# Three weight blocks instead of five ahead of the first gathered rows

## The edit

One constant. SyncE issues three blocks, not five, before it waits for the first gathered rows; blocks 3, 4 and 5 follow that wait. Both layers use the constant. The blocks, their order, their slots and all arithmetic are the same.

```
-UNITS, EARLY_UNITS, HEAD_UNITS = 10, 6, 5
+UNITS, EARLY_UNITS, HEAD_UNITS = 10, 6, 3
```

## What the kernel has to compute

```
def expert_block(args):
    xblk, e = args
    hid = jax.nn.silu(xblk @ w_gate[e]) * (xblk @ w_up[e])
    return hid @ w_down[e]
...
for i in range(DEPTH):
    mix = ...
    h = _layer_norm(ALPHA * h + mix, *norms[i][0])
    h = _layer_norm(ALPHA * h + _hier_moe(h, *moes[i]), *norms[i][1])
```

## Where the time went without the edit

| what | value |
|---|---|
| time, median of 3 runs | 2354.85 us (2353.66 to 2357.27) |
| the profiled execution | 2359.76 us, its span 2357.8 us |
| TensorE matmul busy | 2188.0 us, 93% of the span |
| DMA mean over the span | 225 GB/s |
| weight blocks, median from issue to landing | 25.7 (gate), 27.2 (up), 32.2 us (down) |
| the two gathers of 651 to 653 us, and those of 1771 to 1773 us, median from issue to landing | 8.3 and 8.8 us |
| the layers' 76 scatters of rows (also indirect transfers), issue to landing, min/median/max | 2.9/8.1/13.0 us |
| gate loads that TensorE's matmul of line 1884 waited for, both layers together | 8.5 us, 2 times |
| share of the DMA engines, 850 to 950 and 950 to 1050 us | 1.01 and 0.89 |

### Profiler output for the unedited kernel

How to read it: one execution, slowest core, us unless ns; L and a number is a source line. 1 busy time by engine, 2 the same in 40 slices (tenths; PEclk the granted TensorE clock), 3 DMA queues, 4 the chain that set the end, 5 groups by cost and what they waited for, 6 DMA issues and landing times. The chain is left out here.

```text
span 2357.8 us, 33523 instructions
## 1 busy us (share of the span) xinstructions
PE 2188.0 (93%) x13475; PEld 1240.7 (53%) x13475; DVE 766.4 (33%) x1608; ACT 486.0 (21%) x904; POOL 308.5 (13%) x263
## 2 busy tenths in 40 slices
PE   7999999999689999999968999999967999999994
PEld 5787656655454555455434555555544455545541
DVE  7652236652611111111173444442261111111116
ACT  2222236611001001000023444431100100100001
POOL 7253000011011111111030000001101111111102
PEclk9999999999789999999988999999978999999998
DMA  4110002112399999899885111111239999989987
GB/s 159 38 37 1 21 1 72 32 40 70 141 401 418 420 419 418 343 398 410 368 298 165 40 32 29 40 39 37 71 135 395 414 421 418 420 350 393 413 367 306
DMA packets 148199, 529.81 MB, mean 225 GB/s; under 512 B 43874, under 2 KB 66946, under 8 KB 131664
## 3 DMA queue, kind: packets, MB, share of 16 engines
q1 hardware_dynamic: 134608, 493.84, 53.2%
q0 software_dynamic: 13312, 33.84, 3.7%
q10 hardware_dynamic: 128, 0.02, 0.0%
HBM read 499.99 MB, written 39.98 MB: 229 GB/s over the span
## 5 line engine op out<-in xcount | busy, mean ns | idle before, releaser
L1884 PE MATMUL l_main_pgu<-l_w_ring,l_ex_xT 128*64 128x256 f32 (+1 forms) x4992 | 473.5, 385 | 11.8 <-DMA l_w_ring<-in_l_moe_w_gate 8.5
L1884 PEld LDWEIGHTS l_main_pgu<-l_w_ring,l_ex_xT 128*64 128x64 f32 (+1 forms) x4992 | 285.6, 129 | 188.9 <-issue 41.5
L1930 PE MATMUL l_main_py<-l_w_ring,l_ex_hT 128*64 128x512 f32 (+1 forms) x1248 | 231.9, 595 | 1.9 <-DVE l_ex_hT L2002 1.9
L1881 PE MATMUL l_main_pgu<-l_w_ring,l_ex_xT 128*128 128x512 f32 x384 | 170.1, 597 | 1.7 <-DMA l_w_ring<-in_l_moe_w_gate 1.6
L1998 DVE TENSOR_TENSOR l_ex_hid<-l_ex_sil,l_main_pgu 128x256 f32<-128x256 f32 (+1 forms) x76 | 35.2, 463 | 376.0 <-PE l_main_pgu L1884 278.8
L2343 PE MATMUL lru_pr<-h2T,lru_wz 128*128 128x352 f32 (+1 forms) x480 | 144.4, 462 | 10.3 <-ACTq L2398 10.3
L2002 DVE COPY l_ex_hT<-l_main_ph 128x256 f32<-128x256 f32 (+1 forms) x76 | 35.4, 466 | 363.7 <-PE l_main_ph L1905 363.7
L2361 PE MATMUL lru_pg<-h2T,lru_wz 128*128 128x512 f32 x320 | 148.7, 592 | 0.0
L1930 PEld LDWEIGHTS l_main_py<-l_w_ring,l_ex_hT 128*64 128x64 f32 (+1 forms) x1248 | 69.2, 127 | 132.1 <-issue 124.8
L1976 ACT ACTIVATE l_ex_sil<-l_main_pgu 128x256 f32<-128x256 f32 (+1 forms) x76 | 31.7, 417 | 464.9 <-PE l_main_pgu L1884 372.5
L2343 PEld LDWEIGHTS lru_pr<-h2T,lru_wz 128*128 128x128 f32 x480 | 92.6, 193 | 63.1 <-ACTq L2398 10.7
(11 more groups left out here) (462 smaller groups left out, 2719.8 us busy)
## 6 DMA issues: line engine op xcount, KB each, us to landing
l_w_ring<-in_l_moe_w_gate SPq DMA_DIRECT2D x64, 2048.0 KB, 25.7
l_w_ring<-in_l_moe_w_up SPq DMA_DIRECT2D x64, 2048.0 KB, 27.2
l_w_ring<-in_l_moe_w_down SPq DMA_DIRECT2D x64, 2048.0 KB, 32.2
l_y<-expert_rows SPq DMA_DIRECT2D x32, 512.0 KB, 7.7
h_rows<-H SPq DMA_DIRECT2D x24, 512.0 KB, 5.2
lru_wz<-in_l_w_in SPq DMA_DIRECT2D x20, 512.0 KB, 5.1
w_in<-in_l_w_in SPq DMA_DIRECT2D x4, 2048.0 KB, 9.0
H<-h_rows SPq DMA_DIRECT2D x16, 512.0 KB, 9.8
```

Of the source, the lines that this page charges most:

```text
L1881: last = pe.matmul(out[:], x[:, k, :], w[0][:, k, :], start=k == 0, stop=k == KD - 1)
L1884: last = pe.matmul(out[HALF * h + o:HALF * h + o + m, 0:256], x[:, k, it.at + o:it.at + o + m], w[n][:, k, 256 * h:256 * h + 256], start=k ...
L1930: last = pe.matmul(py[b][HALF * h + o:HALF * h + o + m, :], hT[:, c % 2, HALF * (c // 2) + o:HALF * (c // 2) + o + m], ws[n][:, c, 512 * h ...
```

## On the chip

Change in run time: +0.56%.

With three blocks ahead the kernel took 2370.11 us (median of 6, 2365.55 to 2374.08), before 2355.36 us (median of 6, 2353.66 to 2361.36). The ratio is 1.0056 with a 95% interval of 1.0044 to 1.0069, that is 10.4 to 16.3 us slower. The forecast was 2366 us, 2360 to 2373.

What follows compares the result with a forecast made beforehand. The prediction took the weight stream, not TensorE, to bound the kernel: two blocks' 9.9 us less the gather's 3.5 to 5 us gain, about 5.5 us per layer, twice, gave 2354.85 + 11 = 2366 us, range 2360 to 2373.

Steps and rivals of the forecast that it cites:

- The stream binds, not TensorE: From 665 us the DMA engines are full at 420 GB/s; TensorE catches up once per layer, waiting 3.69 and 4.80 us.
- The gather lands 3.5 to 5 us earlier, since it finds empty engines: Three blocks run dry near 647 us, before the gather is issued; rows land near 656, not 660.1; TensorE begins that much earlier.
- The stream is late by 5.5 us per layer, 9.9 us for two blocks less the gather's gain: Two blocks, 4.2 MB, must still move after the gather: 9.9 us at 420 GB/s, less 3.5 to 5 us, about 5.5 us.
- The second item's blocks land shortly before it asks for them: Blocks 3 to 5 land just before the second item needs them, or TensorE waits a little, within slack it loses later anyway.
- The head start is eaten at the wait of 825 us: TensorE's start 3.5 to 5 us earlier is lost at its gate block wait in layer 0, which ends 5.5 us later.
- Nothing behind that wait gives the time back: After the wait of 825 us the 5.5 us delay stays; layer 1 has the same order and the same wait.
- That a wait costs no more than its length: Not stated, implied in the sum: each layer's late wait adds its 5.5 us, with no further term.
- The sum: +11 us: Twice 5.5 us, one delay per layer, on 2354.85 us: 2366 us; slower by over 0.2% was given 0.82.
- The way to the other side: 825 us wait accidental, or stream slack over 6 us: earlier rows count 4 us per layer, 2347 us; faster by over 0.2%: 0.06.

## Afterwards

### Why the prediction held

**The main cause**: the DMA queue runs dry. The kernel lost 14.75 us (2355.36 to 2370.11), most of it because after three blocks nothing more is issued until the gathered rows have landed. From 645 to 660 us of layer 0 the engines moved 3015 KB instead of 6280; 2470 KB, 5.9 us at 420 GB/s, were still missing at 665 us, and the same happens in layer 1 (19 GB/s from 1768 to 1773 us, before 423). That a late stream alone is enough was shown by the kernel with five blocks and one additional, useless block behind them: +11.7 us with TensorE starting as before. That the stream's gap and not the early start does it was shown by four blocks: TensorE starts as early, the gap is nearly closed, and the loss is 2.2 us.

Point by point:

- *The stream binds, not TensorE.* Right. The rows from which the prediction read 420 GB/s begin at 700 us; from 665 to 700 us it was 414. The kernel before waited for weights not once in each layer but once more in layer 0, 1.58 us at 1116.68. With TensorE started some 10 us later in each layer the changed kernel took only 2.3 us more (2373.67 against 2371.38 us, within the uncertainty).
- *The gather lands 3.5 to 5 us earlier, since it finds empty engines.* Right: in layer 0 4.5 us from issue to landing instead of 8.5, so 4.0 us less (layer 1: 4.3 instead of 8.9, 4.6 us less). The Trainium skill says in "DMA: Bandwidth & Descriptors", section "Issuing engines are not separate DMA queues", that transfers issued by ScalarE, SyncE or GpSimd run on the same 16 DMA engines and interleave. The trace agrees: GpSimd's gather took about half the time when SyncE's weights were out of the way.
- *The stream is late by 5.5 us per layer, 9.9 us for two blocks less the gather's gain.* Right in size, though 4.2 MB at 420 GB/s are 10.0 us. The product at which TensorE had waited for weights before was released 4.9 and 6.9 us later in one execution, 6.2 and 5.5 in another; the mean is 5.9 us. The 10.0 us less the measured gains of 4.0 and 4.6 would give 6.0 and 5.4.
- *The second item's blocks land shortly before it asks for them.* Right, narrowly: the second item did not wait, the third did.
- *The head start is eaten at the wait of 825 us.* This step failed. There was hardly slack ahead of that point: TensorE waited 2.18 us at 681.56, and 7.4 us in all up to and with 746.19, where the kernel before had no wait at all. The wait at 746.19 is that of the first large item's gate product (16 products of 128x512). From there on it was already 6.8 us behind (layer 1: 10.2 us), and at 829.46 it got 4.6 us back (layer 1: 5.3 us): 1.8 us because it had less to wait for than before, 2.8 us because the products behind the wait ran at the full clock this time (layer 1: 3.2 and 2.0 us).
- *Nothing behind that wait gives the time back.* Right on the mean only: counted at the last transposition of a layer the delay was 3.1 and 7.0 us in one profile, 7.9 and 5.3 in another, 5.8 us on the mean. In layer 0 the later wait near 1117 us, which the prediction did not count, sets that delay.
- *That a wait costs no more than its length* was taken for granted in the sum, and missed: TensorE's granted clock fell at some of the longer waits. Windows of the changed kernel, layer 0:

```profile
740.00:746.00 6.00, 2.61 (x16) 1.25 (x12) 1.08 (x2) 0.37 (x1) 2.04 (x2) 0.88 1.01 425
746.00:756.00 10.00, 9.81 (x18) 4.18 (x18) 0.00 (x0) 0.04 (x1) 0.00 (x0) 0.73 1.00 413
825.00:832.00 7.00, 5.14 (x38) 2.33 (x35) 0.75 (x1) 0.00 (x0) 1.00 (x1) 1.00 1.02 427
```

and of the kernel before:

```profile
821.00:825.00 4.00, 0.32 (x2) 0.00 (x0) 0.75 (x1) 0.00 (x0) 1.00 (x1) 0.85 1.02 426
825.00:832.00 7.00, 6.99 (x36) 3.90 (x37) 0.14 (x1) 0.38 (x1) 0.00 (x0) 0.60 1.01 428
```

In the kernel before the wait of 3.69 us had the same effect at 825 us: 0.60, and 32 products took 6.45 us, not 3.67. After, the wait there was 1.86 us, the stretch had 1.00 and the products took 3.67. The loss moved from one wait to the other, so in layer 0 it nearly cancels (+2.6, -2.8). In layer 1 of the changed kernel two waits paid it (5.36 for 3.67 us, 9.87 for 7.13: 4.4 us) and one no longer did (5.71 for 3.67: -2.0 us). The Trainium skill describes the same in "TensorE: Matmul & The Clock Gate", section "Part 1: The HAM clock gate (the "warmup" mystery)": the default is the throttled state, and activity releases it. The trace agrees: 0.50 in the kernel before from 655 to 660 us, where TensorE did nothing, and 1.00 from 700 to 750 us, where it was busy throughout.
- *The sum: +11 us.* 11 was forecast, 14.75 and 14.9 were measured, with intervals from 10.4 to 18.6 us: right in direction and range, the middle 4 us low. In the two profiles of the changed kernel the two stages account for 10.1 and 13.2 us. The remaining 2 to 5 us are not attributed, since the kernel before has one trace only, of an execution 4.4 us above its median, and the profile with 10.1 us is of one 4.6 us below its own. Outside the two stages these traces took 1273.6 us before, 1269.3 and 1272.3 us after, with the same instructions.
- *The way to the other side*, the earlier rows counting 4 us per layer, did not come true. It needed slack of over 6 us in the stream, and TensorE already ran into the stream at the third item.

### What to carry to other kernels

A wait that puts a small, urgent transfer ahead of a bulk stream costs the stream every microsecond in which the queue is empty. What counted here is whether the bytes issued before the wait last until the urgent transfer is issued and nearly landed. Here three blocks ran out near 647 us, 4 us before the gather was issued, four just reached it, five nearly covered it, at +14.75, +2.2 and 0 us. Five leave a smaller gap of their own, 237 GB/s from 660 to 665 us of the kernel before; six blocks were not tried. Where a stream runs at the engines' limit and its consumer catches up with it, as here, look for what delays the stream: here a start of the consumer some 4 us earlier bought nothing, and some 12 us of stream lost in the two layers cost 14.75 us.

### What the runs showed that I had not expected

- A margin can be invisible in the waits. The gate product of the first large item of layer 0 waited 0 us before. With three blocks it started 4.2 us later, counted from the stage's first weight issue, while the stream was 5.9 us late; so its margin before was some 2 us, by my estimate from these two numbers. In layer 1 it started over 7 us later with the stream 6.8 us late: no margin at all. A trace shows waits, not how nearly they came.
- The sum of the waits is no measure of the loss. TensorE waited for gate blocks for 10.1 us in the kernel before, 18.4 us with four blocks ahead (+2.2 us of time), 24.0 us with three (+14.75), and 11.0 us with three and TensorE's start held back in each layer (+17.2). What an early start gains is lost again as waiting; when a wait ends, counted from the start of the stage, is what tells.
- The length of a wait alone does not say whether the clock falls. At the gate product of the first large item of layer 1, 16 products took 7.13 us after a wait of 2.79 us (a second profile of the changed kernel), but 9.87 us after 2.69 us (its first profile) and 8.83 us after 1.81 us (TensorE held back). So this term comes and goes between executions by 2 to 3 us per wait.
- One trace of each kernel is a weak measure of a difference of 0.6%: the profiled executions differed by 5.8 us where the medians differ by 14.75.
